# Three row blocks of the output projection inside the last attention, late weights by casting DMAs, and the last row block in thirds

## The edit

Nine units `A` (three row blocks, three column groups each) are added as filler to the last head: each sums 15 of the 16 heads in PSUM, and ScalarE copies the sum into `part`, which GpSimd adds to the residual `hT`. The last head's term of these blocks is a single matmul for each column group, made later beside blocks 4 to 6. Block 3 starts with heads 0 to 14 while the end of the last head's attention is still on its way. The units ahead of the last head are put in another order (`LAST`). `mixT` and part of `hT` are loaded earlier, into places that the normalized input leaves. All late weights come straight into bfloat16 by casting DMAs that GpSimd issues; the staging buffers and the casts on ScalarE and GpSimd are gone, and there are more weight buffers (9 for `wo`, 5 for `wup`, 3 for `wdn`). The sum of squares moves from GpSimd to VectorE; the last row block is added, squared, summed and normalized in three column groups. In cross-attention the first results lie in four banks in place of two, half of the last `xg` copies are ScalarE's, and the last three sums of squares are made inside the first step of the up-projection.

```diff
-LAST = "Q0 V0 V1 Q1 V2 V3 Q2 V4 V5 Q3 V6 G0 V7 T0 T1".split()
+LAST = "Q0 V0 Q1 V1 Q2 V2 Q3 V3 V4 G0 V5 V6 T0 T1 V7".split()
...
+    if p == NH - 1:
+        return [(p, 'A', i, 5) for i in range(9)]
...
+PARTS = 3
+EV = []
+for _c in range(PARTS, 16):
+    if PARTS < _c <= 2 * PARTS:
+        EV += [(_c - PARTS - 1, cg) for cg in range(3)]
+    EV += [(_c, None)] if _c < 15 else [(15, cg) for cg in range(3)]
+HORD = []
+for _c, _g in EV:
+    if _c not in HORD:
+        HORD.append(_c)
+HAT = {c: max(i for i, ev in enumerate(EV) if ev[0] == c) + 1 for c in HORD}
+NEV = len(EV)
...
+    wsb = [over("wsb%d" % i, [128, KC, 128], BF16, aWS + 4096 * i) for i in range(6)]
+    wob = [wsb[0], wsb[1], wk, wq, wvv] + wsb[2:]
...
+                if n == DONE_AT[(15, 'V', 1)] + 1:
+                    sp.wait_ge(s_unit, UDONE(15, 'V', 1))
+                    sp.wait_ge(s_mixout[0], 16 * 29)
+                    sp.wait_ge(s_mixout[1], 16 * 28)
+                    sp.dma_start(out=mixT[:, 0:14, :], in_=mixT_d[0:14].rearrange("h p n -> p h n")).then_inc(s_mixin, 16)
+                    sp.dma_start(out=mixT[:, 14, 0:SQ], in_=mixT_d[14, :, 0:SQ]).then_inc(s_mixin, 16)
+                if n == DONE_AT[(15, 'V', 3)] + 1:
+                    sp.wait_ge(s_unit, UDONE(15, 'V', 3))
+                    sp_h(0)
         sp.wait_ge(s_unit, LASTU[15])
-        for i in range(2):
-            sp.wait_ge(s_mixout[i], 16 * 30)
-        sp.dma_start(out=mixT[:, 0:15, :], in_=mixT_d[0:15].rearrange("h p n -> p h n")).then_inc(s_mixin, 16)
-        for i in range(3):
-            sp_ws(('o', i, 0))
-            sp.dma_start(out=hT[:, 4 * i:4 * i + 4, :], in_=xh_d[i].rearrange("p (k c) -> p k c", k=4)).then_inc(s_hin[i], 16)
-        sp.dma_start(out=hT[:, 12:16, :], in_=xh_d[3].rearrange("p (k c) -> p k c", k=4)).then_inc(s_hin[3], 16)
...
+    def pool_late(u):
+        kind, a, b = u
+        src = {'o': wo_d, 'q': wcq_d, 'c': wco_d}[kind][a] if kind in 'oqc' else (wup_d[a, b] if kind == 'u' else wdn_d[a, b])
+        if kind == 'o':
+            dst = flat(wob[a % 9][:])
...
+        pool.dma_start(out=dst, in_=src).then_inc(s_late[LCH[u]], 16)
+    def pool_part(c):
+        pool.wait_ge(s_part, 3 * c + 3)
+        pool.wait_ge(s_hin[0], 16)
+        pool.tensor_tensor(out=hT[:, c, :], in0=hT[:, c, :], in1=part[:, c, :], op=ALU.add).then_inc(s_padd, 1)
+    def pool_xg(c, lo, hi):
+        pool.tensor_scalar(out=xg[:, c, lo:hi], in0=hT[:, c, lo:hi], scalar1=gain(G_X, c), scalar2=None, op0=ALU.mult).then_inc(s_xg, 1)
...
-                if p == NH - 1 and k in (20, 26, 32):
-                    if k == 20:
-                        pool.wait_ge(s_unit, LASTU[15])
-                    pool_ws(('o', (k - 20) // 6, 0), flat(wob[(k - 20) // 6][:]))
+                if p == NH - 2 and k in (2, 3, 4):
+                    pool_late(('o', k - 2, 0))
+                if n == DONE_AT[(15, 'Q', 3)] + 1:
+                    pool_late(('o', 3, 0))
+                if p == NH - 1 and k in (2, 5, 10, 20, 30):
+                    pool_late(('o', 4 + (2, 5, 10, 20, 30).index(k), 0))
+                if p == NH - 1 and k in (15, 28):
+                    pool_part((15, 28).index(k))
...
     def pool_after():
+        pool_part(2)
         pool.wait_ge(s_pv, NM * 16)
-        for c in range(16):
-            pool.wait_ge(s_h1, c + 1)
-            pool.tensor_scalar(out=xg[:, c, :], in0=hT[:, c, :], scalar1=gain(G_X, c), scalar2=None, op0=ALU.mult).then_inc(s_xg, 1)
-            pool.wait_ge(s_sq1, c + 1)
-            if c == 0:
-                pool.tensor_copy(out=acc1[:], in_=sq1[0][:]).then_inc(s_acc, 1)
+        for c in HORD:
+            if c < 15:
+                pool.wait_ge(s_h1, HAT[c])
+                pool_xg(c, 0, NQ)
             else:
-                pool.wait_ge(s_acc, c)
-                pool.tensor_tensor(out=acc1[:], in0=acc1[:], in1=sq1[c % 2][:], op=ALU.add).then_inc(s_acc, 1)
-        pool.wait_ge(s_wo, 16)
+                for cg in range(3):
+                    pool.wait_ge(s_h1, NEV - 2 + cg)
+                    pool_xg(c, CW * cg, CW * (cg + 1))
+            if c + 9 < 16:
+                pool_late(('o', c + 9, 0))
+            if 7 <= c < 11:
+                pool_late(('q', c - 7, 0))
+        pool.wait_ge(s_wo, NEV)
         for k in range(4):
-            pool_ws(('c', k, 0), wco[:, k, :])
+            pool_late(('c', k, 0))
         for cg in range(3):
             for c in range(16):
                 if c == 0:
                     pool.wait_ge(s_r2, R2NO[('q', cg, 3)] + 1)
+                if c % 4 == 0:
+                    i = 4 * cg + c // 4
+                    if i < 10:
+                        pool_late(('u', i // 2, i % 2))
+                if cg == 2 and c % 2:
+                    continue
                 pool.wait_ge(s_h2, 16 * cg + c + 1)
                 pool.tensor_scalar(out=xg[:, c, CW * cg:CW * (cg + 1)], in0=hT[:, c, CW * cg:CW * (cg + 1)], scalar1=gain(G_FFN, c), scalar2=None, op0=ALU.mult).then_inc(s_xg2, 1)
-            if cg < 2:
-                pool.wait_ge(s_acc, 16)
-                pool_ws(('u', cg, 0), flat(wg[cg][:]))
-                pool_ws(('u', cg, 1), flat(wu[cg][:]))
...
+    def pe_wo_part(idx, lo, hi):
+        i = UNO[(15, 'A', idx)]
+        c, cg = idx // 3, idx % 3
+        if lo == 0:
+            bank_free(pe, i)
+            if idx == 0:
+                pe.wait_ge(s_mixin, 32)
+            if cg == 0:
+                late_in(pe, ('o', c, 0))
+        for kc in range(lo, hi):
+            if kc == 14 and idx == 0:
+                pe.wait_ge(s_mix, 60)
+            ins = pe.matmul(ps[:, BANK[i], 0:CW], lhsT=wob[c][:, kc, :], rhs=mixT[:, kc, CW * cg:CW * (cg + 1)], start=(kc == 0), stop=(kc == 14))
+        if hi == 15:
+            ins.then_inc(s_unit, 1)
...
         pe_pv(NM * NH - 1)
+        late_in(pe, ('o', 3, 0))
+        pe_wo(3, 0, 0, 15)
         pe_denom(63)
...
+    def pe_wo(c, cg, lo, hi):
+        for kc in range(lo, hi):
+            ins = pe.matmul(ps[:, 3 * (c % 2) + cg, 0:CW], lhsT=wob[c % 9][:, kc, :], rhs=mixT[:, kc, CW * cg:CW * (cg + 1)], start=(kc == 0), stop=(kc == KC - 1))
+        if hi == 16 and (c == 15 or cg == 2):
+            ins.then_inc(s_wo, 1)
+    def pe_wo_rest(c, cg):
+        m = 3 * c + cg
+        if m == 0:
+            pe.wait_ge(s_osb, 64)
+        elif m == 1:
+            pe.wait_ge(s_dsb, 64)
+        else:
+            pe.wait_ge(s_h1, EV.index(((m - 2) // 3, (m - 2) % 3)) + 1)
+        pe.matmul(ps[:, 6 + m % 2, 0:CW], lhsT=wob[c][:, 15, :], rhs=mixT[:, 15, CW * cg:CW * (cg + 1)], start=True, stop=True).then_inc(s_wo, 1)
+    def pe_sum1(cg):
+        pe.wait_ge(s_acc, 16 + cg)
+        if cg == 0:
+            pe.wait_ge(s_h1, HAT[14])
+        pe.matmul(ps[:, cg, 0:CW], lhsT=onesf[:], rhs=acc1[:, CW * cg:CW * (cg + 1)], start=True, stop=True).then_inc(s_sum1, 1)
     def pe_after():
-        for c in range(16):
-            ws_cast(pe, ('o', c, 0))
-            if c == 0:
-                pe.wait_ge(s_mixin, 16)
-            if c >= 2:
-                pe.wait_ge(s_h1, c - 1)
+        for c in range(PARTS, 16):
+            if c > PARTS:
+                late_in(pe, ('o', c, 0))
+            if c == PARTS + 1:
+                pe.wait_ge(s_part, 9)
+            if c >= PARTS + 2:
+                pe.wait_ge(s_h1, HAT[c - 2])
             for cg in range(3):
-                for kc in range(KC):
-                    if c == 0 and cg == 0 and kc == 15:
-                        pe.wait_ge(s_mix, 64)
-                    ins = pe.matmul(ps[:, 3 * (c % 2) + cg, 0:CW], lhsT=wob[c % 3][:, kc, :], rhs=mixT[:, kc, CW * cg:CW * (cg + 1)], start=(kc == 0), stop=(kc == KC - 1))
-            ins.then_inc(s_wo, 1)
-        pe.wait_ge(s_osb, 64)
-        pe.wait_ge(s_dsb, 64)
+                if PARTS < c <= 2 * PARTS:
+                    pe_wo_rest(c - PARTS - 1, cg)
+                if c > PARTS or cg:
+                    pe_wo(c, cg, 0, 15)
+                if c > PARTS:
+                    pe_wo(c, cg, 15, 16)
+            if c == PARTS:
+                pe.wait_ge(s_mix, 64)
+                for cg in range(3):
+                    pe_wo(c, cg, 15, 16)
+        pe_sum1(0)
         pe_q2(0, 0)
-        pe.wait_ge(s_acc, 16)
-        pe.wait_ge(s_h1, 16)
-        for cg in range(3):
-            ins = pe.matmul(ps[:, cg, 0:CW], lhsT=onesf[:], rhs=acc1[:, CW * cg:CW * (cg + 1)], start=True, stop=True)
-        ins.then_inc(s_sum1, 1)
-        for h in range(1, 4):
-            pe_q2(0, h)
+        pe_sum1(1)
+        pe_q2(0, 1)
+        pe_sum1(2)
+        pe_q2(0, 2)
+        pe_q2(0, 3)
...
         for c in range(16):
             pe_co(2, c)
             if c >= 3:
                 pe_sum2(2, c - 3)
-        for c in range(13, 16):
-            pe_sum2(2, c)
...
+                    if it == 0 and j == 0:
+                        for i in range(13, 16):
+                            pe_sum2(2, i)
...
+    def act_part(idx):
```

(255 more changed lines are left out.)

140 lines of the change are left out of this document (49 added, 91 removed).

## The program it belongs to

```python
h = x
proj = rmsnorm(h, attn_norm_g) @ w_in                     # q, k, v of 8 MoBA and 8 FoX heads, head size 128
mixed = concat(moba_attention(...), forgetting_attention(...))
h = h + mixed @ w_o                                       # output projection, 2048 x 2048
h = h + cross_attention(rmsnorm(h), rmsnorm(mem), ...)    # 4 heads, 256 memory tokens
h = h + conv_ffn(rmsnorm(h), w_up, conv_w, conv_b, w_down)  # 5632 wide, gated, causal conv of width 3
return rmsnorm(h, final_norm_g)
```

## The kernel as it stood

| what | before |
|---|---|
| median of 3 runs | 2661.97 us (2661.55 to 2670.55) |
| profiled execution, time | 2677.17 us |
| span of its slowest core | 2676.1 us (cores: 2648.1 to 2676.1 us) |
| PE busy | 2563.9 us, 96% of the span |
| DVE, ACT, POOL busy | 56%, 46%, 23% |
| chain that ended last | PE 86%, DMA 5%, DVE 3%, ACT 2%, issue 2% |
| median time of a `wup` load, issue to landing | 6.0 us |

### Profiler output for the unedited kernel

One profiled execution on the slowest core, in us unless ns is written; L12 is line 12 of the kernel. 1 busy time (PEld: TensorE's weight loads), 2 busy tenths in 40 slices (PEclk: granted clock), 3 DMA queues, 4 the chain that ended last, 5 costly groups with the idle time before them and its releaser, 6 DMA issues.

```text
span 2676.1 us, 63539 instructions; the slowest of 8 cores (2648.1 to 2676.1 us)
## 1 busy us (share of the span) xinstructions
PE 2563.9 (96%) x22838; PEld 1886.5 (70%) x22838; DVE 1497.4 (56%) x2622; ACT 1234.1 (46%) x2244; POOL 617.0 (23%) x462
## 2 busy tenths in 40 slices
PE   6999999999999999999998899899999999999996
PEld 4666677777777777777777565688888888844442
DVE  4557556786665444656788512577676776710004
ACT  4547565444446555565445444544444444421211
POOL 0002332322000000333330275711111111133223
PEclk8879999999999999999999999999999999999998
DMA  9746433433222222233442944275444443356554
GB/s 253 237 122 153 106 91 87 112 101 71 44 62 68 51 44 60 64 87 94 112 104 44 312 162 142 86 231 176 157 147 150 146 158 143 123 194 201 168 193 145
DMA packets 102211, 347.87 MB, mean 130 GB/s; under 512 B 12064, under 2 KB 32400, under 8 KB 87056
## 3 DMA queue, kind: packets, MB, share of 16 engines
q1 hardware_dynamic: 93552, 314.41, 37.0%
q0 software_dynamic: 8352, 29.40, 6.9%
HBM read 346.91 MB, written 26.25 MB: 139 GB/s over the span
## 4 chain that ended last, share of the span: by engine, by line
PE 86%; DMA 5%; DVE 3%; issue 2%; ACT 2%; POOL 0%; SPq 0%; DVEq 0%; ACTq 0%; POOLq 0%
PE ps L1182 23%; PE ps L829 18%; PE ps L838 14%; PE ps L1198 10%; PE ps L1109 4%; PE ps L995 4%; PE ps L965 4%; PE ps L851 2%; PE ps L1207 1%; PE ps L1002 1%; DMA sb_wv<-wh 1%; PE ps L1089 1%; DVE sb_h L1802 1%; PE ps L1071 1%; DMA sb_xp<-xr 1%
## 5 line engine op out<-in xcount | busy, mean ns | idle before, releaser
L1595 DVE TENSOR_TENSOR sb_dacc<-sb_P,sb_dacc 128x516 f32<-128x516 bf16 x576 | 446.5, 775 | 203.9 <-ACT sb_P L1280 150.4
L829 PE MATMUL ps<-sb_x,sb_wk 128*128 128x512 bf16 x1920 | 467.7, 384 | 12.4 <-DVE sb_cs L1482 5.2
L838 PE MATMUL ps<-sb_wv,sb_x 128*128 128x128 bf16 x7168 | 450.4, 219 | 11.9 <-DMA sb_wv<-wh 5.5
L838 PEld LDWEIGHTS ps<-sb_wv,sb_x 128*128 128x128 bf16 x7168 | 424.5, 98 | 27.2 <-issue 14.9
L829 PEld LDWEIGHTS ps<-sb_x,sb_wk 128*128 128x128 bf16 x1920 | 187.3, 98 | 193.8 <-issue 34.5
L1435 ACT ACTIVATE sb_y<-sb_t,sb_convb,sb_convw 128x512 f32<-128x512 f32 x176 | 143.3, 814 | 360.4 <-DVE sb_t L1771 359.7
L1198 PE MATMUL ps<-sb_aT,sb_wd 128*128 128x512 bf16 x1232 | 266.1, 379 | 0.0
L1279 ACT ACTIVATE sb_P<-ps,sb_fb,sb_rS 128x258 bf16<-128x258 f32 x320 | 181.2, 566 | 181.5 <-PE ps L965 149.7
L995 PE MATMUL ps<-sb_P,sb_VV 128*128 128x258 bf16 (+1 forms) x1280 | 244.1, 273 | 8.0 <-DVE sb_P L1577 4.3
L965 PE MATMUL ps<-sb_q,sb_kT 128*128 128x258 bf16 (+1 forms) x1280 | 245.4, 270 | 4.7 <-ACT sb_P L1273 2.3
L1273 ACT ACTIVATE sb_P<-ps 128x516 bf16<-128x516 f32 x264 | 156.6, 602 | 153.6 <-PE ps L965 118.2
(11 more groups left out here) (191 smaller groups left out, 3723.1 us busy)
## 6 DMA issues: line engine op xcount, KB each, us to landing
sb_ws<-wup SPq DMA_DIRECT2D x88, 1024.0 KB, 6.0
sb_ws<-wdn SPq DMA_DIRECT2D x64, 704.0 KB, 8.0
sb_xp<-xr SPq DMA_DIRECT2D x64, 512.0 KB, 8.7
sb_cs<-csk_d SPq DMA_DIRECT2D x64, 512.0 KB, 3.6
sb_ws<-wo SPq DMA_DIRECT2D x16, 1024.0 KB, 6.6
sb_m<-mask_d SPq DMA_DIRECT2D x42, 258.0 KB, 3.8
sb_cs<-csq_d SPq DMA_DIRECT2D x32, 258.0 KB, 3.1
sb_hT<-xh SPq DMA_DIRECT2D x4, 2064.0 KB, 31.9
```

The costliest lines, as they stand in the source:

```text
L829: ins = pe.matmul(ps[:, BANK[i], 0:n], lhsT=w[:, kc, :], rhs=src[:, kc, c0:c0 + n], start=(kc == 0), stop=(kc == KC - 1))
L838: ins = pe.matmul(ps[:, BANK[i], 128 * t:128 * t + 128], lhsT=src[:, kc, c0:c0 + 128], rhs=wvv[:, kc, :], start=(kc == 0), stop=(kc == KC ...
L1595: dve.tensor_tensor(out=dacc[:], in0=P[:], in1=dacc[:], op=ALU.add).then_inc(s_da, 1)
```

## Measured

New time over old: 0.9917, so faster.

The changed kernel took 2641.35 us (median of 5 runs). Against the kernel before, run on the same chip, the ratio is 0.9917, with a 95% interval of 0.9896 to 0.9937: 22 us faster. In some executions the cores of one die have a lower granted clock than the others and the time is longer by some per cent; ratios and comparisons here are without these.

What follows compares the result with a forecast made beforehand. TensorE was taken to limit the output projection but not the last attention, which has holes. The terms -19.9 + 6 - 6.5 - 1.5 gave about -22 us, so 2640 us, range 2626 to 2653.

Steps and rivals of the forecast that it cites:

- The last attention had holes: Last attention, 1450 to 1525 us: PE idle some 16 us together, not all of which the filler can fill.
- The step that failed: End of the last attention: moves by some 6 us in all, new order's gain and block 3's cover counted in.
- The saving between projection and cross-attention: Projection's last matmul to first normalized query: 20.3 us falls to PE's own 13 to 14, 6.5 us saved.
- the one at the end of cross-attention: End of cross-attention: the change may give 1.5 us there.
- The first term: The 6.5 us saving after the projection, whose last matmul was put near 1615.9 us.
- Attention and projection together: Last attention and output projection: 19.9 us off the projection, attention's end moved by 6 us; together -13.9.
- the rest: Stages behind the projection: 6.5 us saved before cross-attention and 1.5 us at its end, together -8.0.
- Weights cast by the DMAs: Up-projection: PE is busy 283.00 of 283.00 us, so casts taken from other engines give nothing.
- The strongest case against: Last attention: filler delays it by all 19.9 us, earlier loads hold the first unit another 18 us; 2672 us; slower 0.05.

## Looking back

### Why the prediction was right, and which of its steps failed

The prediction was -22 us, 2640 us; measured were 2641.35 us and a ratio of 0.9917. That the total is met so closely is luck: the two attentions at the end got longer by more than was forecast, the stages behind them shorter by about as much. The stages below are the medians of the eight cores, where core 1 is not named.

**What makes the kernel faster.** Mainly the filler: three row blocks leave the output projection, which gets 19.6 us shorter by that, and go into the last attention, which gets 10.3 us longer. With the filler alone left out the kernel was at 0.9957 of before, not 0.9917. The last attention had holes, as the prediction said: PE was idle for 17.0 us in it before on core 1, where the prediction had counted some 16. But they were not all there for the filler: with the new order of units alone on the kernel before, PE was idle 10.6 us there, and in the changed kernel without the filler 7.9 us.

**What else does.** From the last denominator (the last sum by which the attention's result is divided) on, the projection of all 16 blocks took 109.9 us in the changed kernel without the filler and 114.1 before. 15 matmuls now run ahead of that mark while the last head's end is under way, and the first 6 us, where the granted clock was 0.63 before on core 1, are at the full clock. Between projection and cross-attention 7.9 us are saved, 3.0 of them by adding and normalizing the last row block in three column groups: with that block taken whole the stretch took 14.2 instead of 11.2 us on cores that kept their clock. The rest came with the sum of squares leaving GpSimd, which was busy 12.63 of 18.90 us there before and the last to be waited for; that share was not undone by itself. Part of it is the clock: behind that wait the granted clock was 0.50, and the sums over partitions took 3.78 us, now 1.74. Cross-attention gained 4.9 us, which no run took apart.

**The step that failed.** The prediction let the end of the last attention move by 6 us in all, the filler's stretch less a gain from the new order of units. It moved by 17.5 us (15.1 on core 1), 15.6 of it one attention earlier, in which the prediction saw no cost: 59.6 became 75.2 us. About 8 us are a load of `mixT`, moved up and 3.6 MB long, ahead of a mask on the same queue: on core 1 the mask landed after 14.7 us where the median is 3.7, and with the load cut into 14 pieces and laid between the steps the stretch fell to 67.4 us. The Trainium skill, on the page "DMA: Bandwidth & Descriptors" in the section "Two DMAs through the same engine are not ordered", says that within one queue of one DMA engine descriptors start in order; by that rule a small load behind a long one pays for it, and the trace agrees, with the mask landing 3.9 us behind the whole load and, behind a piece, after 7.7 us at most. No run put the mask on another queue, so DMA engines that were simply full (0.98 busy) are not ruled out. The rest came with the new order of units: alone, on the kernel before, it made the last attention 6.1 us shorter and the one ahead of it 7.6 us longer, with a ratio of 1.0011. The prediction had booked the first of these and not the second. Why the second is so long is only in part known: with the load in pieces and the last head's block choice, which is work of VectorE, back in its old place, the stretch was 2.4 us shorter and the last attention 1.9 us longer. The other 5.5 us stay open.

**The steps that were too small.** The saving between projection and cross-attention was put at 6.5 us and the one at the end of cross-attention at 1.5; they measured 7.9 and 4.9 us. The first term was close for a wrong reason: it took the projection's end from the chain of waits (1615.9 us), where the last row block's 48 matmuls are not shown since the chain had left PE by then; PE ended its last one at 1622.7 us. The stretch to the first normalized query was then 13.5 us and not 20.3, and what was saved is better counted to the first product of cross-attention, 19.1 before and 11.2 us after. Attention and projection together were put at -13.9 and gave -6.4 us (-9.0 on core 1); the rest was put at -8.0 and gave -12.8.

**What held.** Weights cast by the DMAs give nothing where PE is full: from the first up-projection matmul to the end the kernel took 959.0 us before and 958.9 after. The strongest case against, an attention delayed by all of the filler and a first unit waiting for its loads, did not come: the filler cost 10.3 of its 19.6 us, and the early loads hurt the masks of the attention ahead, not the filler.

### What to carry to other kernels

Filler is worth what it saves less what it stretches, so count the holes that remain after the rest of the change, not those before it: here 7.9 us, not 17. When a load is moved earlier, look at what stands behind it in its queue: cut a long load into pieces of the size of its neighbours' and lay them between the steps. Work moved out of a stall can take the stall along: here it went into an attention where VectorE was already busy 49.17 of 59.50 us, and the two attentions together got no shorter. So time both stages, the one that is relieved and the one that takes the work. And compare stages on all cores: one core alone hid 2 us here.

### What the runs showed of the hardware

A pause of PE can cost more than its length. With the last row block taken whole, PE paused for 2.80 us on all eight cores. On one core the granted clock was then 0.50 (1.2 GHz) for 4.60 us, and 16 matmuls took 4.59 us; on another, which kept 2.4 GHz, they took 2.33 us. Two more cores lost 1.7 us behind the pause, five lost none. So the same short pause lengthened the stretch by 3.0 us on one core and by 6.1 us on another, within one execution. After a pause of 6.7 us, behind the late mask in the changed kernel, the granted clock was 0.67 in the mean of 10 us.
